# A decoder layer's input norm: weight moved onto the projection weights, token scale into TensorE's transposes, projection begun on half the tokens

### Which function is being tuned?

```python
xn = x * rsqrt(mean(x * x, -1) + 1e-5) * norm1_g         # 1024 x 1024
proj = xn @ w_in                                         # 1024 x 3328
...
# RWKV-7 heads and differential attention from proj, output projection, residual,
# second norm, top-4-of-32 mixture of experts, final norm
```

### What was edited?

The norm weight is no longer broadcast to all partitions and multiplied into the tokens. It is loaded by channel (128 x 8), and VectorE multiplies every weight chunk by it in place before its head is made. The token's inverse root is put on a diagonal (identity times the root, 128 x 128), and the transpose becomes a matmul with that diagonal as the moving operand. TensorE crosses six tiles, multiplies chunk 0 with tokens 0 to 511, crosses the last two tiles, and does chunk 1 on the first half and then both chunks on the second half; from chunk 2 on the order is that of before. The roots of tiles 4 to 7 are taken in one chain. GpSimd waits with its masks until the tokens are split, the tiles are crossed into the other four PSUM banks, and the squares are written to SBUF instead of PSUM.

The diff, without the renaming of semaphores:

```diff
@@ -149,7 +149,8 @@
             xl = sbp("x_rest", [P, KT, T], f32r)
             xin = [t[:, j, :] for t in (qcT, kcT) for j in range(CT)]
-            g1b = vd[:, 4:6, :].rearrange("p a n -> p (a n)")
+            diag = vT[:, 0, 0:2 * P].rearrange("p (a n) -> p a n", a=2)
+            g1c = sbp("g1c", [P, KT])
             ssq = sbp("ssq", [P, NT])
             rstd = sbp("rstd", [P, 4, NT])
@@ -172,7 +173,7 @@
             with nc.Block() as block:
                 def quarter(j, hf):
-                    return (PS[:, 2 * (j % 2) + hf, :].rearrange("p (a n) -> p a n", a=4),
+                    return (PS[:, 4 + 2 * (j % 2) + hf, :].rearrange("p (a n) -> p a n", a=4),
                             (slice(None), slice(4 * hf, 4 * hf + 4), slice(j * P, (j + 1) * P)))
                 def target(n):
@@ -187,6 +188,7 @@
                     link(pool.affine_select(out=ident[:, :], in_=ident[:, :], compare_op=ALU.not_equal, fill=1.0,
                                             base=0, pattern=[[-1, P]], channel_multiplier=1))
                     pool.sem_inc(s_id, 1)
+                    pool.wait_ge(s_trD, 2 * NT)
                     link(pool.memset(ones[:, :], 1.0))
                     link(pool.memset(same[:, :, :], 1.0))
                     for n in range(len(LEVELS) + 1):
@@ -223,9 +225,11 @@
                 @block.sync
                 def _(sp):
-                    sp.dma_start(g1b[:, :], A["norm1_g"][0].partition_broadcast(P)).then_inc(s_g1, 16)
                     for j in range(NT):
                         sp.dma_start(xin[j], x_rows[j]).then_inc(s_xi[j // 2], 16)
+                        if j == 1:
+                            with nc.allow_non_contiguous_dma(reason="norm weight by channel"):
+                                sp.dma_start(g1c[:, :], A["norm1_g"][0].rearrange("(k p) -> p k", p=P)).then_inc(s_g1, 16)
                     def weights(n):
                         sp.dma_start(wf[:, n % 2, :, :], w_in[:, :, n * P:(n + 1) * P]).then_inc(s_wr[n % 2], 16)
@@ -256,12 +260,12 @@
                 @block.scalar
                 def _(act):
                     def head(n):
-                        act.wait_ge(s_wr[n % 2], 16 * (n // 2 + 1))
+                        act.wait_ge(s_wg, n + 1)
                         act.activation(wh[:, n % 2, :, :], wf[:, n % 2, :, :], ACT.Copy).then_inc(s_wh, 1)
                     def square(j):
                         act.wait_ge(s_xi[j // 2], 32)
-                        act.activation(pair(3), xin[j], ACT.Square, accum_out=ssq[:, j:j + 1]).then_inc(s_sq, 1)
+                        act.activation(rT[:, 0, :], xin[j], ACT.Square, accum_out=ssq[:, j:j + 1]).then_inc(s_sq, 1)
                         act.wait_ge(s_sq, j + 1)
                     for j in range(4):
@@ -273,8 +277,8 @@
                             act.activation(xh[dst], src, ACT.Copy).then_inc(s_trA, 1)
                         if j + 4 < NT:
                             square(j + 4)
-                        if j >= NT - 2:
-                            head(j - NT + 2)
+                        if j in (1, 3):
+                            head(j // 2)
                     act.wait_ge(s_mul, 2)
                     act.activation(lamt[:, 2:4], lamt[:, 0:2], ACT.Exp).then_inc(s_lam, 1)
                     act.wait_ge(s_omu, 1)
@@ -301,32 +305,58 @@
                 @block.vector
                 def _(dve):
                     link = linker(dve, own_dve)
-                    dve.wait_ge(s_g1, 16)
+                    dve.wait_ge(s_id, 1)
+
+                    def weigh(n):
+
+                        dve.wait_ge(s_wr[n % 2], 16 * (n // 2 + 1))
+                        w = wf[:, n % 2, :, :]
+                        dve.tensor_tensor(w, w, g1c[:, :].unsqueeze(2).to_broadcast([P, KT, P]), ALU.mult).then_inc(s_wg, 1)
                     def rest(n):
                         dve.wait_ge(s_wh, n + 1)
                         dve.tensor_tensor(wl[:, n % 2, :, :], wf[:, n % 2, :, :], wh[:, n % 2, :, :].bitcast(f32),
                                           ALU.subtract).then_inc(s_wl, 1)
+                    def roots(j, m):
+                        dve.wait_ge(s_sq, j + m)
+                        r = [rstd[:, n, j:j + m] for n in range(4)]
+                        link(dve.tensor_scalar(r[1], ssq[:, j:j + m], 1.0 / D, NORM_EPS, ALU.mult, ALU.add))
+                        inverse_root(dve, link, *r)
+
                     def scale(j):
-                        if j % 2 == 0:
-                            dve.wait_ge(s_sq, j + 2)
-                            r = [rstd[:, n, j:j + 2] for n in range(4)]
-                            link(dve.tensor_scalar(r[1], ssq[:, j:j + 2], 1.0 / D, NORM_EPS, ALU.mult, ALU.add))
-                            inverse_root(dve, link, *r)
-                        dve.scalar_tensor_tensor(xin[j], xin[j], rstd[:, 0, j:j + 1], g1b, ALU.mult, ALU.mult).then_inc(s_xs, 1)
-
-                    scale(0)
-                    scale(1)
-                    for j in range(NT):
-                        if j + 2 < NT:
-                            scale(j + 2)
+                        if j >= 2:
+                            dve.wait_ge(s_tr, 2 * j - 2)
+                        dve.tensor_scalar(diag[:, j % 2, :], ident[:, :], rstd[:, 0, j:j + 1], None, ALU.mult).then_inc(s_dg, 1)
+
+                    def x_split(j):
                         for hf in range(2):
                             dve.wait_ge(s_trA, 2 * j + hf + 1)
                             src, dst = quarter(j, hf)
                             dve.tensor_tensor(xl[dst], src, xh[dst].bitcast(f32), ALU.subtract).then_inc(s_trD, 1)
-                        if j >= NT - 2:
-                            rest(j - NT + 2)
+
+                    roots(0, 2)
+                    scale(0)
+                    scale(1)
+                    roots(2, 2)
+                    dve.wait_ge(s_g1, 16)
+                    weigh(0)
+                    scale(2)
+                    x_split(0)
+                    scale(3)
+                    x_split(1)
+                    rest(0)
+                    weigh(1)
+                    roots(4, 4)
+                    scale(4)
+                    x_split(2)
+                    scale(5)
+                    x_split(3)
+                    rest(1)
+                    for j in range(4, NT):
+                        if j + 2 < NT:
+                            scale(j + 2)
+                        x_split(j)
                     dve.wait_ge(s_par, 16 * 12)
                     link(dve.tensor_scalar(omu_c[:, :], mu_c[:, :], -1.0, 1.0, ALU.mult, ALU.add))
                     dve.sem_inc(s_omu, 1)
@@ -348,36 +378,55 @@
                         dst = target(n)
                         dve.scalar_tensor_tensor(dst[:, 1:T], pair(n % 4)[:, 0:T - 1], mu_c[:, n:n + 1], dst[:, 1:T],
                                                  ALU.mult, ALU.add).then_inc(s_evD, 1)
+                        weigh(n + 2)
                         rest(n + 2)
                     for n in range(NR + 2, NW):
+                        weigh(n)
                         rest(n)
                 @block.tensor
                 def _(pe):
                     pe.wait_ge(s_id, 1)
-                    for j in range(NT):
-                        pe.wait_ge(s_xs, j + 1)
+                    def cross(j):
+
+                        pe.wait_ge(s_dg, j + 1)
                         for k in range(KT):
                             if j >= 2 and k % 4 == 0:
                                 pe.wait_ge(s_trD, 2 * (j - 2) + k // 4 + 1)
-                            ins = pe.transpose(PS[:, 2 * (j % 2) + k // 4, (k % 4) * P:(k % 4 + 1) * P],
-                                               xin[j][:, k * P:(k + 1) * P], ident[:, :])
+                            ins = pe.matmul(PS[:, 4 + 2 * (j % 2) + k // 4, (k % 4) * P:(k % 4 + 1) * P],
+                                            xin[j][:, k * P:(k + 1) * P], diag[:, j % 2, :], start=True, stop=True)
                             if k % 4 == 3:
                                 ins.then_inc(s_tr, 1)
-                    pe.wait_ge(s_trD, 2 * NT)
+
                     parts = ((0, 0), (0, 1), (1, 0))
-                    for n in range(NC_):
+
+                    def project(n, th):
+                        pe.wait_ge(s_trD, NT * (th + 1))
                         pe.wait_ge(s_wl, n + 1)
                         if n >= 4:
                             pe.wait_ge(s_evA, n - 3)
                             pe.wait_ge(s_evD, min(n - 3, NR))
-                        for th in range(2):
-                            for k in range(KT):
-                                for a, b in parts:
-                                    ins = pe.matmul(PS[:, 2 * (n % 4) + th, :], (wh, wl)[a][:, n % 2, k, :],
-                                                    (xh, xl)[b][:, k, th * 512:(th + 1) * 512],
-                                                    start=(k == 0 and a == b), stop=(k == KT - 1 and a == 1))
```

(26 more changed lines are left out.)

### What does the profiler show before the change?

The page is one execution under the profiler, slowest core; times in us unless marked ns, Lnnn a source line. Parts: engine busy times, 40 slices in busy tenths (PEclk is TensorE's granted clock), DMA queues, the critical chain, the costliest instruction groups (busy, mean ns, idle before and its releaser), DMA issues. The chain is left out here.

```text
span 3027.3 us, 40232 instructions
## 1 busy us (share of the span) xinstructions
PE 2641.0 (87%) x13616; PEld 2168.2 (72%) x13617; DVE 1946.7 (64%) x2640; ACT 1433.7 (47%) x1700; POOL 453.4 (15%) x407
## 2 busy tenths in 40 slices
PE   6999776799899688399999999999999999999960
PEld 5887653688778667278778777877877887777750
DVE  5210284655664344469778878967878997776657
ACT  3211376322332121257656656756756775555541
POOL 3000000422332002301001101110101110000113
PEclk9999898899999788599999999999999999999985
DMA  3111000000000042569869867977968996666647
GB/s 95 49 49 42 15 19 25 1 1 1 1 1 1 16 176 77 178 232 360 276 223 308 296 222 270 371 247 249 345 216 299 371 370 226 215 221 210 235 134 312
DMA packets 275347, 526.39 MB, mean 174 GB/s; under 512 B 19841, under 2 KB 50818, under 8 KB 275138
## 3 DMA queue, kind: packets, MB, share of 16 engines
q1 hardware_dynamic: 254402, 461.25, 44.4%
q0 software_dynamic: 20864, 64.03, 5.9%
HBM read 488.38 MB, written 36.85 MB: 173 GB/s over the span
## 5 line engine op out<-in xcount | busy, mean ns | idle before, releaser
L1724 DVE TENSOR_TENSOR wl<-raw,wh 128x2048 fp32r<-128x2048 f32 x390 | 891.3, 2286 | 114.4 <-ACT wh L1663 105.6
L1663 ACT ACTIVATE wh<-raw 128x2048 fp32r<-128x2048 f32 x390 | 745.6, 1913 | 106.8 <-PE PS L1601 59.4
L1597 PE MATMUL PS<-wh,xt 128*128 128x512 f32 x2048 | 674.2, 395 | 13.4 <-DVE wl L1724 5.0
L1597 PEld LDWEIGHTS PS<-wh,xt 128*128 128x128 f32 x2048 | 386.7, 189 | 96.3 <-issue 9.6
L1597 PE MATMUL PS<-wl,xt 128*128 128x512 f32 x1024 | 400.4, 391 | 0.0
L1597 PE MATMUL PS<-wh,at 128*128 128x512 f32 x1024 | 348.1, 401 | 37.6 <-issue 19.6
L1597 PEld LDWEIGHTS PS<-wh,at 128*128 128x128 f32 x1024 | 192.1, 188 | 86.6 <-issue 23.2
L1597 PEld LDWEIGHTS PS<-wl,xt 128*128 128x128 f32 x1024 | 193.8, 189 | 38.5
L1601 PE MATMUL PS<-wh,xt 128*128 128x512 f32 x544 | 211.6, 389 | 0.0
L1601 PE MATMUL PS<-wl,xt 128*128 128x512 f32 x544 | 211.6, 389 | 0.0
L1674 ACT ACTIVATE at<-PS 128x256 fp32r<-128x256 f32 x196 | 60.6, 345 | 307.0 <-PE PS L1628 307.0
(11 more groups left out here) (360 smaller groups left out, 4663.7 us busy)
## 6 DMA issues: line engine op xcount, KB each, us to landing
raw<-in_exp_w_up_dram SPq DMA_DIRECT2D x262, 1024.0 KB, 6.6
raw<-in_exp_w_down_dram SPq DMA_DIRECT2D x128, 1024.0 KB, 5.2
ys_d<-yb POOLq DMA_DIRECT2D x66, 256.0 KB
win<-in_w_in_dram SPq DMA_DIRECT2D x26, 512.0 KB, 3.9
xo<-in_x_dram SPq DMA_DIRECT2D x8, 512.0 KB, 5.4
h_d<-xo SPq DMA_DIRECT2D x8, 512.0 KB, 3.8
xn_d<-xn SPq DMA_DIRECT2D x8, 512.0 KB, 4.0
hh<-h_d SPq DMA_DIRECT2D x8, 512.0 KB, 8.4
```

The lines of the kernel that those rows point to most:

```text
L1597: ins = pe.matmul(PS[:, to, :], left[0][:, k, x_, :], (wh, wl)[w_][:, u % NSPL, n, :], start=(k == 0 and x_ == w_), stop=False)
L1663: act.activation(wh[:, u % NSPL, :, :], raw[:, u % NRAW, :, :], ACT.Copy).then_inc(e_hi, 1)
L1724: dve.tensor_tensor(wl[:, u % NSPL, :, :], raw[:, u % NRAW, :, :], wh[:, u % NSPL, :, :].bitcast(f32), ALU.subtract).then_inc(e_lo, 1)
```

### How long did it take before?

| What | Value |
|---|---|
| median of 3 runs | 3029.54 us |
| profiled execution, its own time | 3028.82 us |
| its span | 3027.3 us |
| mean granted TensorE clock over the span | 0.939 |
| TensorE busy, whole span | 2641.0 us (87%) |
| VectorE busy, whole span | 1946.7 us (64%) |
| first tile pair: squares' sums read by VectorE, inverse roots done | 10.66 us, 13.18 us |
| GpSimd (masks and constants) busy in the first 30 us | 23.61 us |
| TensorE's granted clock from 30 to 36 / 40 to 43.5 / 48 to 50 us | 1.00 / 0.50 / 1.00 |
| TensorE busy from 60 to 70, and from 100 to 200 us | 10.00 of 10.00, 100.00 of 100.00 us |
| TensorE idle before the two pairs of last chunks, waiting for their rest | 14.3 us in all |

### Faster or slower?

About level: a run takes 0.16% less time than it did.

The changed kernel takes 3024.28 us (median of 20 executions, 3020.68 to 3030.45) against 3029.33 us before (median of 20): ratio 0.9984, 95% interval 0.9977 to 0.9991. That is 5 us, or 0.16%. It lies inside the forecast range and under the forecast's bound of 0.2%, but it is clear of the noise, where the forecast had 3029 and no measurable change.

The account below looks back on a forecast made before the run. VectorE was taken to bound the stage until projection at 43.5 us, TensorE from there. 7.1 us gained against 6.5 given back left minus 0.6 us: 3029 us, range 3023 to 3035, within 0.2% at chance 0.72.

Parts of the forecast that it names:

- a sum for the projection stage alone: Projection stage: 7.1 us gained and 6.5 us given back, minus 0.6 us, no measurable change, 3029 us.
- 7.1 us gained at its head: Head of the projection stage: projection starts 11 us earlier, two crossings (3.9 us) still come after it.
- 6.5 us given back behind it: After projection's start: 1.9 us waiting for chunk 2, 1.3 and 3.3 us before the last two pairs.
- start the projection for good 11 us earlier: Head of the stage: projection starts near 32.5 us instead of 43.5, 11 us earlier.
- The root chain of the last four tiles: Before projection: a chain of 2.5 us that waits until ScalarE has squared tile 7, near 26 us.
- the two crossings: Last two tiles, crossed after projection's start: 1.94 us each, 3.9 us taken off the head's gain.
- The wait for chunk 2: Its load waits for chunk 0, ending 5.4 us before chunk 2 is wanted; 7.3 needed, 1.9 us of waiting.
- The products before the last two pairs: End of the stage, nothing hides them: 1.3 us at the first pair, 3.3 us at the second.
- the product would be hidden behind the other chunks: Mid-stage: a chunk takes 10.9 us, and this slack hides VectorE's weight product.
- faster case: Chunk 0 and the squares come early, projection from 28 us: 3024 us; faster by over 0.2% had chance 0.14.
- slower case: First chunk waits for tiles 4 and 5 until 36 us, 6.5 us paid, longer half clock: 3036 us; chance 0.14.
- what counts is when TensorE starts for good, and every gap in it later: Projection stage: VectorE binds until 43.5 us, then TensorE, busy without a gap, sets the time.

### Why was the prediction right about the stage and missed the gain?

The prediction was 3029 us, from a sum for the projection stage alone: 7.1 us gained at its head, 6.5 us given back behind it. The time, 3024.28 us, lies in its range of 3023 to 3035, but the 5 us come from a place that the sum does not contain.

**The main cause of the 5 us** is not in the changed stage. The kernel before loses 3.95 us at the first turn of its expert loop, TensorE waiting for instructions and then restarting at half clock, and the changed kernel does not, because its TensorE program is 189 instructions longer ahead of the loop. The original kernel with 189 satisfied waits added where TensorE is idle, and nothing else, took 0.9982 of its own time (3022.23 against 3027.98 us), and its expert stage fell from 1634.6 to 1629.2 us; the change took 0.9984. The changed kernel with 67 waiting instructions more, 256 in all against the original, had the stall again (3.65 us), an expert stage of 1635.7 us, and was not measurably faster than the original (0.9996, interval 0.9987 to 1.0005). By the Trainium skill, "Runtime: NRT & Kernel Launch", section "Instruction fetch mechanics", a taken branch to a place outside the instruction memory's current window has to wait for a fetch, and instructions come in blocks of 256. The traces agree with it as far as they go: the stall sits at the turn of a loop, a shift of 189 removes it and one of 256 brings it back, and in both kernels that stall a 16 KB packet of the DMA queue "instruction" starts 0.3 to 0.6 us ahead of the stall, where it comes 12 us ahead of the turn in the others. That TensorE waits for a fetch is read from this and from the page; that the length of its program decides is what the runs show.

**The sum of the stage: right, in part because errors in its terms offset each other.** The prediction summed the change to minus 0.6 us at the end of the projection stage. Attention starts at 352.6, 350.2 and 350.4 us in three traces with the changed stage, against 351.7 and 351.8 us in two with the old one: on average 0.7 us earlier, within a scatter of about 2 us.

**Its terms.** That TensorE would start the projection for good 11 us earlier, at 32.5 us, was too much: it started at 35.4 and 33.8 us instead of 43.5. The root chain of the last four tiles was forecast at 26 us and began at 27.05 in one trace and 25.16 in the other. Behind it the two crossings still waited for the split of an earlier tile (they began at 30.46 and 28.59 us), and they took 5.14 and 5.43 us where 3.9 was reckoned, as the granted clock was 0.50 when they began. The 3.9 came from the old transposes, of which a tile took 1.94 us at a granted clock of 1.00 and also at 0.50; two crossings with the diagonal took 3.73 us at 1.00. Against this, the half clock (1.2 GHz) at the start of the projection, which the original has from 43.5 to about 47 us with matmuls of 0.63 us, was not paid in the changed kernel. The wait for chunk 2 was forecast at 1.9 us and was 2.27, with some 3 us of half clock behind it that the sum had left out. The products before the last two pairs were forecast at 4.6 us (1.3 and 3.3); TensorE's idle time there, which the prediction's "busy without a gap" passes over for the original, rose from 14.3 to 18.8 us, and without the product it was 14.2. That the product would be hidden behind the other chunks was right: from 80 to 280 us TensorE is busy for 200.00 of 200.00 us in both kernels.

**Luck in the other cases.** The prediction's faster case named 3024 us, close to the measured time, for a projection that starts at 28 us; it started at 33.8 to 35.4, so the agreement is chance. Its slower case, 3036 us, had the projection start at 36 us and the costs paid in full. In one trace that nearly happened (35.4 us, and 2.27 and 4.5 us of waiting), and attention still started only 0.9 us later than before.

**The step that failed** was the assumption that only this stage's TensorE work counts: "what counts is when TensorE starts for good, and every gap in it later", with the gaps sought in the projection alone. The length of TensorE's program was not among the things that the change adds, and the row that would have raised the question, an idle time of 3.95 us by "issue" at the loop's turn 1000 us behind the change, was not looked for.

**The order on half the tokens brings nothing.** It lets TensorE start some 4 us sooner, but chunk 0 then ends one half chunk (5.4 us) before chunk 2 is wanted, while its load, product, head and rest need more than 7. With projection begun only after all eight tiles attention started at 348.6 us, and the kernel took 3021.51 us, where 30 executions of the changed one have a median of 3024.8. That variant's ratio to the original, 0.9976, is not told apart from the 0.9982 of the original with nothing but the 189 waiting instructions.

**What stays open.** Which other lengths of the program stall was not tried, nor why the stall is four times as long as the packet ahead of it. The stretch between the start of attention and the first expert matmul took 916.5 to 917.7 us in the traces of the original, padded or not, of the variant with the late projection and of the one without the product, but 920.0 to 924.1 us in the three traces that have both the product and the projection on half the tokens. Its code is the same. The extra time sits mostly in attention in two of the three traces and behind it in the third, and no run told a cause of this from the scatter of TensorE's clock. With it, the stages of the two traces of the changed kernel do not add up to the 5 us of the medians: their executions took 3029.28 and 3024.47 us, that of the original 3028.82.

### What carries over to other kernels?

A change of some microseconds in one stage has to be checked stage by stage: compare the start of each later stage between the traces, since a few instructions more on an engine can move a loop that the change never touches. When an engine's idle time ahead of a loop's first instruction is put down to "issue", lengthen that engine's program by satisfied waits in a place where it is idle; if the stall goes, the loop's place made it. The packets of the DMA queue "instruction" around the gap are a first hint. And before the order of chunks is split to start early, work out when the next buffer is released: two half-chunks interleaved hold both buffers longer.

### What did the runs show of the hardware?

- A turn of a loop can cost TensorE 3.65 to 3.95 us, or nothing, by the place of the loop in its program: kernels with 13852 and 14108 TensorE instructions stalled (one trace each), those with 14041 did not (six traces). The two that stalled end 28 instructions behind a multiple of 256, the others 217. The expert stage around it is 5 to 8 us longer with the stall, as TensorE also restarts at half clock (granted clock 0.50).
- A satisfied semaphore wait is not free in bulk: 189 instructions, each holding two of them, kept TensorE from about 2.4 us, when its first semaphore was given, until 22.98 us, some 0.11 us each.
- Code arrives in packets of 16 KB on the DMA queue "instruction", each 0.9 to 2.2 us long: 54 or 55 of them in a kernel, by the length of TensorE's program, the last by 1350 us, and none in the 1.68 ms of the execution behind the loop's first turn.
- A 128 x 128 float32 block crossed by a matmul with a diagonal is recorded as two matmuls. Two tiles of eight blocks took 3.73 us at a granted clock of 1.00, 1.87 us each, against 1.94 us for a tile's transposes; the norm's scale so costs TensorE nothing at full clock. Where the clock stood at 0.50 at their start, two tiles took 5.14 and 5.43 us, while a tile's transposes took 1.94 us at 0.50 too.
